# RWKV time mixing: the norm of y on the scalar engine, unit by unit

### Which function is being tuned?

```python
y, s_new = wkv7_scan(r, decay, k, v, kk, a, s0.astype(jnp.float32))
mean = jnp.mean(y, -1, keepdims=True)
var = jnp.mean(jnp.square(y - mean), -1, keepdims=True)
y = (y - mean) * lax.rsqrt(var + GN_EPS)
y = y * gn_g.reshape(A_HEADS, A_HEAD_DIM) + gn_b.reshape(A_HEADS, A_HEAD_DIM)
y = y + jnp.sum(r * k * r_k, -1, keepdims=True) * v
```

### What does the change do?

VectorE no longer sums, centres or scales y. ScalarE copies y out of PSUM one unit of 64 columns at a time, each with the sum into `ysum`; it squares unit by unit with the bias -mean, summing into `var`; and it scales unit by unit with bias -mean*rstd and scale rstd. VectorE makes the small 128x8 terms (`nmean`, `var`, `shift_y`) and multiplies by the gain.

```diff
@@ -881,22 +882,21 @@
                 dve.wait_ge(s["rk"], t + 1)
                 v.tensor_reduce(bonus[:, t % BONUS_RING, :], by_unit(rkp[:]), AX.X, ALU.add).then_inc(s["bonus"], 1)
 
-            def norm_a(t):
-                yu = by_unit(y[:, t % SLOTS, :])
+            def norm_mean(t):
                 dve.wait_ge(s["y_out"], index[t, 0 if t == NPT else 1] + 1)
-                do(v.tensor_reduce(mean[:], yu, AX.X, ALU.add))
-                do(v.tensor_scalar(mean[:], mean[:], 1.0 / HD, None, ALU.mult))
-                v.tensor_tensor(yu, yu, over(mean[:], HD), ALU.subtract).then_inc(s["centred"], 1)
-
-            def norm_b(t):
+                v.tensor_scalar(nmean[:], ysum[:, t % SLOTS, :], -1.0 / HD, None, ALU.mult).then_inc(s["nmean"], 1)
+
+            def norm_var(t):
                 dve.wait_ge(s["ysq"], t + 1)
-                do(v.tensor_reduce(var[:], by_unit(sqy[:]), AX.X, ALU.add))
                 v.tensor_scalar(var[:], var[:], 1.0 / HD, GN_EPS, ALU.mult, ALU.add).then_inc(s["var"], 1)
 
-            def norm_c(t):
+            def norm_shift(t):
+                dve.wait_ge(s["rstd"], t + 1)
+                v.tensor_tensor(shift_y[:], nmean[:], rstd[:], ALU.mult).then_inc(s["shift_y"], 1)
+
+            def norm_gain(t):
                 yb = y[:, t % SLOTS, :]
-                dve.wait_ge(s["rstd"], t + 1)
-                do(v.tensor_tensor(by_unit(yb), by_unit(yb), over(rstd[:], HD), ALU.mult))
+                dve.wait_ge(s["yscaled"], 2 * t + 2)
                 v.tensor_tensor(by_chunk(yb), by_chunk(yb), param(GG), ALU.mult).then_inc(s["ynorm"], 1)
 
             def state(t, c):
@@ -975,10 +975,10 @@
             for g in range(2):
                 blocks_of_two(0, g)
             for t in range(STEPS):
-                run([(masks, t, 0), (level, t, 1), (masks, t, 1), (norm_a, t - 2), (prep_cprev, t + 1), (level, t, 2),
-                     (prep_kn, t + 1), (state, t - 1, 0), (prep_kp, t + 1), (level, t, 3), (prep_b, t + 1), (norm_b, t - 2),
-                     (prep_w, t + 2), (prep_a, t + 2), (prep_z, t + 1), (level, t, 4), (prep_kk, t + 2), (state, t - 1, 1),
-                     (level, t, 5), (norm_c, t - 2), (turned, t + 1), (prep_bonus, t + 1),
+                run([(masks, t, 0), (level, t, 1), (masks, t, 1), (norm_mean, t - 2), (prep_cprev, t + 1), (level, t, 2),
+                     (prep_kn, t + 1), (state, t - 1, 0), (prep_kp, t + 1), (level, t, 3), (prep_b, t + 1), (norm_var, t - 2),
+                     (prep_w, t + 2), (prep_a, t + 2), (prep_z, t + 1), (norm_shift, t - 2), (level, t, 4), (prep_kk, t + 2), (state, t - 1, 1),
+                     (level, t, 5), (norm_gain, t - 2), (turned, t + 1), (prep_bonus, t + 1),
                      (mask_zb, t + 1, 0), (mask_zb, t + 1, 1), (blocks_of_two, t + 1, 0), (blocks_of_two, t + 1, 1),
                      (prep_ss, t + 2)])
 
@@ -1051,18 +1051,31 @@
                     act.wait_ge(s["u_mm"], index[t, c] + 1)
                     a.copy(U[:], bank[U_BANK][:, 0:GW]).then_inc(s["u"], 1)
 
+            y_unit = lambda t, u: y[:, t % SLOTS, HD * u:HD * (u + 1)]
+
             def rec_y(t, c):
                 if (t, c) in index:
                     act.wait_ge(s["out_mm"], index[t, c] + 1)
                     if t >= SLOTS:
                         act.wait_ge(s["gated"], t - SLOTS + 1)
-                    a.copy(by_side(y[:, t % SLOTS, GW * c:GW * (c + 1)]), of_chunk(GW // 2)).then_inc(s["y_out"], 1)
-
-            def norm_sq(t):
-                act.wait_ge(s["centred"], t + 1)
-                a.activation(sqy[:], y[:, t % SLOTS, :], ACT.Square).then_inc(s["ysq"], 1)
-
-            act.wait_ge(s["decay_at"], 3)
+                    for q in range(HP):
+                        src = psum[:, R_BANK + q % 2, GW // 2 + HD * (q // 2):GW // 2 + HD * (q // 2 + 1)]
+                        m = a.activation(y_unit(t, HP * c + q), src, ACT.Identity, accum_out=ysum[:, t % SLOTS, HP * c + q:HP * c + q + 1])
+                    m.then_inc(s["y_out"], 1)
+
+            def norm_sq(t, c):
+                act.wait_ge(s["nmean"], t + 1)
+                for u in range(HP * c, HP * c + HP):
+                    m = a.activation(sqy[:, HD * u:HD * (u + 1)], y_unit(t, u), ACT.Square, bias=nmean[:, u:u + 1], accum_out=var[:, u:u + 1])
+                if c:
+                    m.then_inc(s["ysq"], 1)
+
+            def norm_scale(t, c):
+                act.wait_ge(s["shift_y"], t + 1)
+                for u in range(HP * c, HP * c + HP):
+                    m = a.activation(y_unit(t, u), y_unit(t, u), ACT.Identity, bias=shift_y[:, u:u + 1], scale=rstd[:, u:u + 1])
+                m.then_inc(s["yscaled"], 1)
+
             prep_lora(0)
             prep_sq(0)
             prep_tanh(0)
@@ -1076,8 +1089,8 @@
                 turned(0, name)
             for t in range(STEPS):
                 run([(rec_rhs, t - 1, 0), (new_tx, t, 1), (prep_exps, t + 1), (rec_u, t - 1, 0), (prep_pprev, t + 1),
-                     (new_tx, t, 2), (prep_pend, t + 1), (norm_sq, t - 2), (rec_y, t - 1, 0), (prep_lora, t + 2), (new_tx, t, 3),
-                     (rec_rhs, t - 1, 1), (rec_u, t - 1, 1), (new_tx, t, 4), (prep_tanh, t + 2), (prep_sq, t + 2),
+                     (new_tx, t, 2), (prep_pend, t + 1), (norm_sq, t - 2, 0), (rec_y, t - 1, 0), (prep_lora, t + 2), (norm_sq, t - 2, 1), (new_tx, t, 3),
+                     (rec_rhs, t - 1, 1), (rec_u, t - 1, 1), (new_tx, t, 4), (prep_tanh, t + 2), (prep_sq, t + 2), (norm_scale, t - 2, 0), (norm_scale, t - 2, 1),
                      (turned, t + 1, "b"), (new_tx, t, 5), (turned, t + 1, "z"), (turned, t + 1, "r"), (rec_y, t - 1, 1)])
 
         @block.tensor
```

More of the change, by code:

```diff
@@ L601, in time_mix @@
         bonus = sb("bonus", [P, BONUS_RING, UNITS])
-        mean, var, rstd = [sb(n, [P, UNITS]) for n in ("mean", "var", "rstd")]
+        ysum = sb("ysum", [P, SLOTS, UNITS])
+        nmean, var, rstd, shift_y = [sb(n, [P, UNITS]) for n in ("nmean", "var", "rstd", "shift_y")]
         zn, rn = sb("zn", [P, AW]), sb("rn", [P, AW])
@@ L623, in time_mix @@
                  "zb_in masked eye_in x1 x_first y_mm ym tx_mm tx_new zk_mm rhs_mm rhs u_mm u s_mm s_new out_mm y_out "
-                 "centred ysq var rstd ynorm gated stored0 stored1 pool dve", kept)
+                 "nmean ysq var rstd shift_y yscaled ynorm gated stored0 stored1 pool dve", kept)
         block = ctx.enter_context(nc.Block())
```

### What does the profiler show before the change?

How to read it: one execution, slowest core, us unless ns; L and a number is a source line. 1 busy time by engine, 2 the same in 40 slices (tenths; PEclk the granted TensorE clock), 3 DMA queues, 4 the chain that set the end, 5 groups by cost and what they waited for, 6 DMA issues and landing times. The chain is left out here.

```text
span 2016.3 us, 44032 instructions; the slowest of 8 cores (1996.4 to 2016.3 us)
## 1 busy us (share of the span) xinstructions
PE 1700.9 (84%) x19185; PEld 1485.4 (74%) x19185; DVE 866.4 (43%) x1781; ACT 390.0 (19%) x959; POOL 730.3 (36%) x430
## 2 busy tenths in 40 slices
PE   6699999999999967888888888389979999978345
PEld 6699999999999956777777767368767777756221
DVE  3210122222233337788877787586560000045133
ACT  2200000000021113443333433211130000035010
POOL 3022201221133124455555544478435466300111
PEclk9799999999999989998898999599989999979577
DMA  7622234443331263234364320248123433245512
GB/s 174 131 72 84 71 131 142 147 137 130 113 103 52 67 126 70 43 58 81 62 160 127 58 48 13 63 144 256 59 96 116 147 118 114 91 136 169 158 49 80
DMA packets 126960, 211.51 MB, mean 105 GB/s; under 512 B 16485, under 2 KB 78024, under 8 KB 126402
## 3 DMA queue, kind: packets, MB, share of 16 engines
q1 hardware_dynamic: 110018, 147.37, 24.7%
q0 software_dynamic: 16064, 50.41, 10.3%
q10 hardware_dynamic: 688, 10.93, 1.9%
HBM read 145.41 MB, written 75.81 MB: 110 GB/s over the span
## 5 line engine op out<-in xcount | busy, mean ns | idle before, releaser
L212 PE MATMUL ei_ps<-ei_w_high,x_high 128*128 128x340 f32 (+6 forms) x1144 | 359.0, 314 | 37.2 <-DVE x_low L263 22.7
L212 PE MATMUL ei_ps<-ei_w_high,x_low 128*128 128x340 f32 (+6 forms) x1144 | 358.5, 313 | 0.0
L212 PE MATMUL ei_ps<-ei_w_low,x_high 128*128 128x340 f32 (+6 forms) x1144 | 358.5, 313 | 0.0
L212 PEld LDWEIGHTS ei_ps<-ei_w_high,x_high 128*128 128x128 f32 (+1 forms) x1144 | 212.5, 186 | 39.7 <-DVE x_low L263 35.2
L190 POOL TENSOR_TENSOR ei_w_high<-ei_w,ei_one 128x2720 fp32r<-128x2720 f32 (+4 forms) x12 | 53.9, 4491 | 497.0 <-PE ei_ps L212 488.3
L212 PEld LDWEIGHTS ei_ps<-ei_w_low,x_high 128*128 128x128 f32 (+1 forms) x1144 | 212.6, 186 | 1.0
L212 PEld LDWEIGHTS ei_ps<-ei_w_high,x_low 128*128 128x128 f32 (+1 forms) x1144 | 212.4, 186 | 1.0
L423 PE MATMUL oi_ps<-oi_w_high,x_high 128*128 128x512 f32 (+1 forms) x352 | 143.3, 407 | 14.9 <-POOL oi_w_low L394 8.0
L423 PE MATMUL oi_ps<-oi_w_high,x_low 128*128 128x512 f32 (+1 forms) x352 | 141.2, 401 | 0.0
L423 PE MATMUL oi_ps<-oi_w_low,x_high 128*128 128x512 f32 (+1 forms) x352 | 141.1, 401 | 0.0
L286 DVE TENSOR_TENSOR ei_stage<-ei_ps,ei_mu 128x336 f32<-128x336 f32 (+5 forms) x85 | 42.8, 504 | 223.0 <-PE ei_ps L212 223.0
(11 more groups left out here) (294 smaller groups left out, 3566.9 us busy)
## 6 DMA issues: line engine op xcount, KB each, us to landing
oi_w<-in_odd_w_in POOLq DMA_DIRECT2D x8, 2048.0 KB, 10.2
em_rkv<-s_p SPq DMA_DIRECT2D x32, 384.0 KB, 5.7
em_rkv<-s_p_before POOLq DMA_DIRECT2D x32, 384.0 KB, 6.7
s_p<-oi_stage SPq DMA_DIRECT2D x42, 256.0 KB
s_p<-ei_stage SPq DMA_DIRECT2D x60, 168.0 KB
s_p_before<-ei_stage SPq DMA_DIRECT2D x60, 168.0 KB
ei_x_in<-in_xT SPq DMA_DIRECT2D x15, 512.0 KB, 6.9
out_kv_sample<-in_cache ACTq DMA_DIRECT2D x15, 512.0 KB, 4.5
```

The source lines that it names most:

```text
L212: mm = nc.tensor.matmul(ps[n % NB][0:rows, 0:cw], x[:, k, :], w[:, k, :], start=(k == 0 and i == 0), stop=(k == KD - 1 and i == 2))
```

### What were the times without the change?

| | |
|---|---|
| time, median of 3 runs | 2019.26 us (2015.08 to 2143.81) |
| profiled execution: its own time | 2018.06 us |
| profiled execution: span | 2016.3 us |
| TensorE busy | 1700.9 us (84%) |
| VectorE busy | 866.4 us (43%) |
| ScalarE busy | 390.0 us (19%) |
| GpSimd busy | 730.3 us (36%) |
| VectorE, mean of y (reduction), its subtraction | 675 ns, 739 ns, once a tile |
| VectorE, multiplication of y by rstd, by the gain | 674 ns, 692 ns, once a tile |
| ScalarE, copy of y out of PSUM, 128x256 | 372 ns, twice a tile |
| ScalarE, copy of 128x8 | 172 ns |

### What was expected?

No engine is full; a chain passing between engines in fixed queue order bounds a step. 2.9 + 2.0 - 0.7 = 4.2 us, taken as 3.8, over seventeen tiles: 65 us on 2018, so 2083 us, range 2045 to 2120.

### Did it help?

Slower: a run takes 2.4% more time than it did.

| | before | after |
|---|---|---|
| time, median | 2018.09 us (2015.08 to 2143.81, 4 runs) | 2066.25 us (2062.82 to 2070.18, 4 runs) |
| profiled execution: time, span | 2018.06, 2016.3 us | 2068.58, 2066.7 us |
| TensorE busy | 1700.9 us | 1697.4 us |
| VectorE busy | 866.4 us | 829.1 us |
| ScalarE busy | 390.0 us | 487.6 us |

The ratio is 1.0242 (95% interval 1.0227 to 1.0258): 48 us slower. In some executions, of either kernel, the cores of one die run at a lower clock and take longer (2143.81 us before is one); ratios leave these out, and where few executions of an experiment are left, the slowest core of the die that kept its clock is given beside them.

The account below looks back on a forecast made before the run.

Parts of the forecast that it names:

- The stall for rstd: VectorE ahead of level four: the shift needs rstd, which GpSimd ends later, so VectorE stalls about 2.9 us each step.
- The scalings: ScalarE ahead of the copies zr: eight scalings, 2.0 us, run almost without a pause, so nearly the full 2.0 us counts.
- VectorE's lighter load: VectorE loses two reductions, the subtraction and the multiplication by rstd, 2.76 us a step; credited with 0.7 us a step.
- both places named: VectorE's reduction of the squares before level four and multiplication before kT, some 0.68 us each.
- The sums fill idle time: ScalarE's 16 activations with a sum, estimated at 0.4 us each, mostly fill idle time.
- VectorE's subtraction of the mean: 739 ns on VectorE, ahead of a wait for TensorE before pprev; its removal gives little.

Follow-up runs that it names:

- the shorter scalings alone: Against the kernel with the change: scaling by two activations of 256 columns a tile instead of eight of 64, dropping most units' own scale and shift; ratio 1.0235.

### Why was the prediction right in its verdict and too high by 17 us?

Forecast: 2083 us, slower by over 2% with a chance of 0.82. Measured: 2066.25 us, ratio 1.0242. The main cause is a wait of 2.8 us in nearly each step, for one tiny product that stands too early in VectorE's list; the rest of the forecast sum came near by errors that cancel.

**The stall for rstd, forecast at 2.9 us a step: right, and the main cause.** VectorE makes the product -mean*rstd ahead of level four of the inversion, while GpSimd ends rstd 2.86 us after VectorE is ready for that product. The wait measured 2.77 us on average, and the part of the step that holds it grew from 12.16 to 15.24 us. With this product moved behind the second state update, and nothing else changed, the kernel took 1.006 times the time before instead of 1.0242: 37 of the 48 us came back. The wait put alone into the kernel before made it take 2068 and 2081 us, beside 2016 to 2031.

**The scalings, forecast at 2.0 us a step: right in place, near in price, with two errors that cancel.** Eight activations of 64 columns stand ahead of zr, ScalarE's copies for the last products of a step. They took 2.75 us from first start to last end, 428 ns each, where 0.25 us each was estimated from a copy of 128x8. But the copy behind them starts 2.6 us later and zr ends 2.2 us later: about 0.4 us fell into a pause that ScalarE had ahead of zr, which the forecast hardly counted. The chain got 2.2 us longer: from level four to the end of zr, at full clock, it took 9.20 us with the scalings and without the stall, and 9.21 us with eight such activations on constants in the kernel before, against 7.01 (the time of that kernel, 2021.62 us, shows little of it, as TensorE kept its full clock in half of the steps). In the kernel with the change it took 9.84, as TensorE's clock was 0.83 behind the stall; that part is 0.6 us and not the scalings'. With the product moved and two activations instead of eight, steps at full clock fell from 30.51 to 28.86 us. The Trainium skill, in *ScalarE: Activation LUTs*, section *What ACT_TABLE_LOAD costs*, gives 186 ns plus 0.833 ns a column, about 93 ns more for each of the two pointer operands, and an overlap of about 93 ns; an estimate by it for eight of 64 columns is 2.75 us, and the trace agrees with 2.75.

**VectorE's lighter load, forecast at -0.7 us a step: the step that failed, it gave nothing in both places named.** Ahead of level four the reduction of 0.68 us went, but the small operation on `var` behind it ends just behind a multiplication of GpSimd, however early it starts: it took 1.24 us alone, and reduction and operation had taken 1.24 us together (925.91 to 927.15 us before, 931.36 to 932.60 after). At the end of the step VectorE's multiplication by rstd went, but the products wait for zr, and VectorE now waits 1.58 us a tile for the scaled y.

**The sums fill idle time: right.** With one activation of 256 columns a chunk for four of 64, in the copy and in the square, the ratio stayed at 1.0254. That was with the stall in place. Without the stall the part of a step ahead of level four, in which the squares lie, took 12.18 us with them against 12.16 before.

**Terms that the forecast did not have: TensorE's clock and one wait.** In the ten steps compared, TensorE before ran part or all of level one at 1.2 GHz: in the step from 908.49 us half the clock was granted from about 911.4 us on, soon behind a stretch of 2.00 us in which TensorE was busy for 0.56, and a 512-column sum on the chain took 2.07 us instead of 1.10. After the change TensorE has 2.4 GHz there in most steps, so that this part takes 6.52 us instead of 8.29, -1.77 us; the half clock comes behind the stall instead, at 0.6 us. Within one kernel (the one before with the wait added) the same part took 8.29, 7.47 or 6.70 us with 6.8, 3.4 or no us of half clock, so 1.6 of the 1.77 us are the clock's. The other 0.2 are VectorE's subtraction of the mean, of which the forecast said that it gives little. The Trainium skill, in *TensorE: Matmul & The Clock Gate*, section *Part 1: The HAM clock gate (the "warmup" mystery)*, says that a gate halves the array's clock by how busy it has lately been. The trace agrees as to the two levels, 0.50 and 1.00, and the fall behind a pause. Another 0.84 us came back at the end of the step: VectorE waited 0.87 us for GpSimd's addition of the unit matrix before, and no longer, as GpSimd's work ahead of that addition now ends 1.9 us behind zr instead of 2.7. This was read in the trace and not tried.

**The sum.** Per step 3.08 for the stall, 2.2 for the scalings, 0.6 for the half clock behind the stall, 1.77 and 0.84 given back: 3.3 us in a typical step, 3.66 on average of ten, against the forecast 3.8. It is near by luck, by errors that cancel: VectorE's 0.7 was not there, and clock and GpSimd's addition were missing. The forecast also took 28.5 us for a step, where a whole one is 30.9. Multiplying by all seventeen tiles was too much: the first three steps together lost 4.9 us and the drain 4.6, and outside the mixing the profiled execution was 6.9 us shorter.

What stays open: which steps get the slow stretch. The traces show where it fell, not a rule that gives it beforehand. Three of the six experiments (the shorter scalings alone, the wait alone and the eight activations alone) came out other than expected by it. Open too is why 12 us stay when the stall is gone; 7.2 of them lie in the drain.

### What carries over to other kernels?

A tiny operation that joins two engines belongs in an in-order list where its input is already there: find the end of its latest input in the timeline before placing it, and put it behind that, just ahead of its reader. Splitting a 512-column activation into eight pays the fixed part eight times; place the pieces where that engine waits for another one, and expect them at full price where it runs without a pause. Where TensorE's granted clock dips within each step, an edit is judged by steps with the same clock, and a pair of edits together as well as singly, since a saved microsecond can move the dip onto the chain.

### What was not expected of the hardware?

- In the kernel before, seven steps in a row had 6.8 us of half clock each, starting in level one, and TensorE was busy for all of the 5.00 us looked at; with a pause of 4.42 us later in the step half clock was found behind that pause.
- A read of the accumulator shows 192 to 212 ns, but the next activation starts before it ends: four copies with sums took from 913.00 to 913.94 us, one starting every 0.20 us, where one 64-column activation alone shows 229 ns.
- VectorE's 128x8 scale and add of `var` took 470 ns on average before and 1089 ns after, with the same operands. In 14 steps of either kernel it ends 0.02 to 0.04 us behind a 128x512 multiplication of GpSimd, having started 0.4 us into it after the change and 1.1 us into it before; where GpSimd did nothing, it took 0.17 us. That the two exclude each other was read in the trace; no run moved one of them.
